# Reordering the second loop of a hybrid layer: where copies, output projection and time step stand between the turns and the product with v

## The diff under test

On ScalarE and VectorE the copies of the turned weights of half 0 go ahead of the squares and the variances of the next tile. On TensorE the time-step product and the first output part (bank 0, slices 0 to 3) go between the turns of half 1 and the product with v of half 0; the turn of the time step goes ahead of the product with v of half 1; the first part of output bank 1 is split, slices 0 and 1 ahead of the turns of o_b, queries and keys, slices 2 and 3 behind them. The last tile (end) keeps its order.

```diff
--- before.py
+++ after.py
@@ -1144,8 +1144,8 @@
                 if before is not None:
                     x1_normed(before)
                 softmax(x, 1)
+                weights_turned(x, 0)
                 squares(n)
-                weights_turned(x, 0)
                 if before is not None:
                     x1_high(before)
                     time_step(before)
@@ -1460,8 +1460,8 @@
                     ins = M(out, pT[0:R, 1, h, 0:R], vcur[0:R, :], start=False, stop=True)
                 ins.then_inc(s["pv_full"], 1)
 
-            def partial(x, n, half):
-                for k in range(4 * half, 4 * half + 4):
+            def partial(x, n, lo, hi):
+                for k in range(lo, hi):
                     if x.sample:
                         pe.wait_ge(s["w_low"], KT + k + 1)
                     for p, (y, wt) in enumerate(((oh, vh), (oh, vl), (ol, vh))):
@@ -1469,13 +1469,13 @@
                                 start=(k == 0 and p == 0), stop=(k == KT - 1 and p == 2))
                 return ins
 
-            def output_start(x, n):
+            def output_start(x, n, lo, hi):
                 if n == 0:
                     pe.wait_ge(s["oa_in"], 32 * x.t + 32)
                     since(pe, s["h2_copied"], x, 1, 2)
                 else:
                     since(pe, s["dtok_made"], x, 1)
-                partial(x, n, 0)
+                partial(x, n, lo, hi)
 
             def turn_ob(x):
                 R = x.R
@@ -1488,7 +1488,7 @@
             def output_end(x):
                 pe.wait_ge(s["ob_low"], x.t + 1)
                 for n in range(2):
-                    partial(x, n, 1).then_inc(s["out_full"], 1)
+                    partial(x, n, 4, KT).then_inc(s["out_full"], 1)
 
             def turn_x1(x):
                 R = x.R
@@ -1549,17 +1549,18 @@
                     turn_x1(before)
                 gate(n)
                 turn_weights(x, 1)
+                if before is not None:
+                    steps_in(before)
+                output_start(x, 0, 0, 4)
                 weighted(x, 0)
                 if before is not None:
-                    steps_in(before)
-                output_start(x, 0)
+                    time_step(before)
                 weighted(x, 1)
-                if before is not None:
-                    time_step(before)
-                output_start(x, 1)
+                output_start(x, 1, 0, 2)
                 turn_ob(x)
                 turn_q(n)
                 turn_k(n)
+                output_start(x, 1, 2, 4)
                 output_end(x)
 
             def end(x):
@@ -1571,9 +1572,9 @@
                 turn_weights(x, 1)
                 weighted(x, 0)
                 time_step(before)
-                output_start(x, 0)
+                output_start(x, 0, 0, 4)
                 weighted(x, 1)
-                output_start(x, 1)
+                output_start(x, 1, 0, 4)
                 turn_ob(x)
                 output_end(x)
                 turn_x1(x)
```

## What the kernel has to compute

```python
q_b = rms_norm(q_b.reshape(B, L, H_B, HD_B), g_q)
k_b = rms_norm(k_b.reshape(B, L, KVH_B, HD_B), g_k)
...
o_b = swa_prompt(q_b, k_b, v_b, sink, table)      # window 128, 8 heads of 64, softmax with a sink
o_b = o_b * jax.nn.silu(z_b)
o = jnp.concatenate([o_a, o_b], axis=-1)
return x + o @ w_out, S, k_rows, v_rows
...
h = rms_norm(x, rms_g)                             # of the next layer
z, xbc, dt = _split(h @ w_in, SPLIT_C)
dt = jax.nn.softplus(dt + dt_bias)
acum = jnp.cumsum(dt * A, axis=1)
```

## The kernel as it stood

| what | value |
|---|---|
| time, median of 3 runs | 3050.02 us (3048.14 to 3057.54) |
| the profiled execution, its time and its span | 3055.4 us, span 3053.5 us |
| TensorE matmul busy | 2790.2 us (91%) |
| TensorE weight load busy | 2321.7 us (76%) |
| VectorE busy | 1766.8 us (58%) |
| ScalarE busy | 1308.5 us (43%) |
| 832 to 916 us (two tiles): PE, DVE, ACT busy | 73.31, 40.09, 33.45 us |
| granted TensorE clock there | 1.00 |

### Its profile

How to read it: one execution, slowest core, us unless ns; L and a number is a source line. 1 busy time by engine, 2 the same in 40 slices (tenths; PEclk the granted TensorE clock), 3 DMA queues, 4 the chain that set the end, 5 groups by cost and what they waited for, 6 DMA issues and landing times. The chain is left out here.

```text
span 3053.5 us, 44872 instructions
## 1 busy us (share of the span) xinstructions
PE 2790.2 (91%) x16154; PEld 2321.7 (76%) x16154; DVE 1766.8 (58%) x4144; ACT 1308.5 (43%) x2635; POOL 45.0 (1%) x165
## 2 busy tenths in 40 slices
PE   6999997888888988499998999999998999699999
PEld 3798886566767766378886888778886888578787
DVE  3344444534444444368888788878887888632322
ACT  3455554433444334234454444544454445321211
POOL 0000000000000000000000000000000000000000
PEclk9999998999999999699998999999998999899999
DMA  5222222322222222533334333433334332154343
GB/s 190 79 88 86 88 88 85 111 78 95 87 101 100 95 81 84 170 102 97 97 101 127 102 97 97 118 115 98 98 105 152 96 96 83 42 204 144 121 145 112
DMA packets 281129, 324.89 MB, mean 106 GB/s; under 512 B 52808, under 2 KB 208971, under 8 KB 276779
## 3 DMA queue, kind: packets, MB, share of 16 engines
q1 hardware_dynamic: 279010, 317.77, 32.7%
q10 hardware_dynamic: 1992, 5.48, 0.5%
HBM read 238.89 MB, written 84.30 MB: 106 GB/s over the span
## 5 line engine op out<-in xcount | busy, mean ns | idle before, releaser
L2146 PE MATMUL bank<-h_high,wx_high 128*128 128x256 f32 (+1 forms) x1536 | 463.5, 302 | 2.4 <-DVE wx_low L2056 2.2
L2146 PE MATMUL bank<-h_high,wx_low 128*128 128x256 f32 (+1 forms) x1536 | 438.3, 285 | 0.0
L2146 PE MATMUL bank<-h_low,wx_high 128*128 128x256 f32 (+1 forms) x1536 | 437.6, 285 | 0.0
L2146 PEld LDWEIGHTS bank<-h_high,wx_high 128*128 128x128 f32 x1536 | 293.9, 191 | 24.7 <-issue 17.1
L2146 PEld LDWEIGHTS bank<-h_high,wx_low 128*128 128x128 f32 x1536 | 293.7, 191 | 17.4 <-issue 14.9
L2146 PEld LDWEIGHTS bank<-h_low,wx_high 128*128 128x128 f32 x1536 | 292.8, 191 | 0.0
L1967 DVE SCALAR_TENSOR_TENSOR conv_acc<-u,convw,conv_acc 128x256 f32<-128x256 f32 (+1 forms) x576 | 247.2, 484 | 13.4 <-ACT conv_acc L1849 11.1
L2137 PE MATMUL bank<-wz_high,h_high 128*128 128x512 f32 (+1 forms) x544 | 225.0, 414 | 4.8 <-DVE wz_low L2061 4.6
L2398 PE MATMUL bank<-wout_high,yT_high 128*128 128x512 f32 (+1 forms) x544 | 212.5, 391 | 6.7 <-DVE wout_low L2367 6.7
L2137 PE MATMUL bank<-wz_high,h_low 128*128 128x512 f32 (+1 forms) x544 | 217.2, 399 | 0.0
L2137 PE MATMUL bank<-wz_low,h_high 128*128 128x512 f32 (+1 forms) x544 | 216.7, 398 | 0.0
(11 more groups left out here) (294 smaller groups left out, 6060.5 us busy)
## 6 DMA issues: line engine op xcount, KB each, us to landing
h_high<-h1T_high_d SPq DMA_DIRECT2D x64, 512.0 KB, 6.0
h_low<-h1T_low_d SPq DMA_DIRECT2D x64, 512.0 KB, 7.0
acb<-acT SPq DMA_DIRECT2D x64, 512.0 KB, 3.8
yT_in<-yT SPq DMA_DIRECT2D x32, 1024.0 KB, 5.2
yT<-yT_t SPq DMA_DIRECT2D x64, 256.0 KB, 3.6
xin<-in_x_prompt SPq DMA_DIRECT2D x16, 512.0 KB, 3.6
h0T_high_d<-hT_high SPq DMA_DIRECT2D x16, 512.0 KB, 2.7
h0T_low_d<-hT_low SPq DMA_DIRECT2D x16, 512.0 KB, 3.5
```

The costliest lines, as they stand in the source:

```text
L2146: ins = M(out, wt[:, k, col:col + P], y[h.par][:, k, h.h0:h.h0 + h.n], start=(k == 0 and p == 0), stop=(k == KT - 1 and p == 2))
```

## Timing with the edit

The kernel needs nearly the same time, 0.24% less.

The changed kernel takes 3046.61 us (median of 12 runs, 3040.31 to 3054.29), the kernel before 3052.81 us in the same runs. The ratio is 0.9976 (95% interval 0.9966 to 0.9985): 6.2 us less. That is beyond the interval, but a third of the 18 us that were forecast. The profiled execution took 3048.28 us, with a span of 3046.4 us.

A forecast was written before the change was run, and what follows sets the result against it. TensorE was taken to bound the kernel where the change acts; 1.2 us less for each of 15 tiles is 18 us, and 3050 less 18 gives 3032 us, range 3024 to 3042.

The forecast's parts named there:

- TensorE bounds the loop, and a tile loses 1.2 us of waits: Second loop: TensorE idles 4.1 us between the turns' end and the second output sum; the last output part starts 1.2 us earlier.
- The early copies make nothing earlier by themselves, since the copy of turned x1 doesn't move: ScalarE and VectorE: half 0's copies are ready early, but turned x1's copy still ends at 860.29, the time-step product starts at 860.35.
- The copy of half 1 becomes 0.6 us later, since pT is in use until half 0's product is done: Ahead of half 1's product with v: its copy needs pT free, so starts at 867.2, 0.6 us later than 866.59.
- The output part split in two hides the wait for the low part of o: Last output part: the low part is ready at 873.8, the part starts near 874.0, so the 1.22 us oT_low wait is gone.
- 1.2 us for each tile, as time: Whole tile of the second loop: last output part starts near 874.0 instead of 875.17, 1.2 us gained in each of 15 tiles.
- The waits that go are the time that goes, and the work between them keeps its duration: Turns to last output part: wait before the time-step product grows from 0.57 to about 2.5 us; that output part still ends at 865.3.
- the strongest way to a slower kernel: 2.5 us idle lowers TensorE's clock to 1.2 GHz; time-step product and output part take 4.9 us more, about 3106 us; slower 0.04.
- The rest doesn't move: Rest of the tile, the 0.71 us wait for the exponentials included, and the other layers: no change in time.

## Review

### Why the prediction missed: the waits came out, the clock fell

**The main cause.** The measured gain is 6.2 us (3046.61 against 3052.81 us, ratio 0.9976) and not 18 us, because moving the product with v behind the output part left TensorE idle for 2.0 to 2.6 us ahead of the time-step product, and at or shortly behind the end of that idle its granted clock went to the 1.2 GHz level for part of the work. It fell in 12 of the 13 tiles from 668 us on. One fall costs 1.58 us: the time-step product and the twelve output products behind it took 6.32 us with a mean clock of 0.73, and 4.74 us in the one of these tiles with a clock of 1.00. Twelve falls are 19 us; 3046.6 less 19 is an estimate of 3027.6 us for the kernel without them, near the 3032 us that were forecast. With the idle filled by eight matmuls whose result is thrown away, and nothing else changed, the clock stayed at 1.00 over the 13 tiles and the kernel took 3032.82 us against 3057.04 us before, 0.9923.

The Trainium skill, "TensorE: Matmul & The Clock Gate", section "What's actually happening", says that the array runs at 1.2 or at 2.4 GHz, and that a unit which watches how busy it has been switches between them. The trace agrees: the mean clocks of 0.52 to 0.73 are stretches in which the low level gives way to the high one, and 1.00 stands where the idle was filled. The same page, section "HAM oscillation — how this bites in real kernels", tells of a loop that waits for transfers and loses the clock in every round, and advises to restructure such a loop so that TensorE stays warm. The waits of that loop are longer ("DMA-wait ~3-5µs") than those here; in this trace 12 of 13 tiles lost the clock behind 2.0 to 2.6 us, at 1.58 us each.

**Point by point.**

- *TensorE bounds the loop, and a tile loses 1.2 us of waits.* Right. A tile before had four waits in the part that changed, 0.57, 1.97, 0.32 and 1.22 us, 4.08 us together. After, there are two, 2.23 and 0.66 us, 2.89 us together: 1.19 us less.
- *The early copies make nothing earlier by themselves, since the copy of turned x1 doesn't move.* Right. It starts 1.94 us behind the start of the turns (850.97 less 849.03) against 2.05 us before (859.01 less 856.96), and so the time-step product had to wait.
- *The copy of half 1 becomes 0.6 us later, since pT is in use until half 0's product is done.* The cause is right: the copy is released by that product, and the wait left is 0.66 us. Counted from the start of the turns, it starts at 9.63 us before (866.59 less 856.96), at 9.93 us in the tile without a fall (1185.65 less 1175.72), and at 11.63 us in one with a fall (860.66 less 849.03): 0.3 us later by the order, and 1.7 us more with the fall.
- *The output part split in two hides the wait for the low part of o.* Right: no wait stands there any more.
- *1.2 us for each tile, as time.* Undersized where the clock holds. The tile without a fall took 39.20 us against 40.92, and with the idle filled a tile took 39.4 us. The terms that were too large: from the start of half 1's product to the next group it was 1.77 us (863.24 less 861.47) and not 1.98, for the three groups of turns 1.01 us (865.73 less 864.72) and not 1.25, and the time-step product with the output part took 4.74 us and not 4.95.
- *The waits that go are the time that goes, and the work between them keeps its duration.* This is the step that failed. The sum took the time-step product at its old 1.93 us, and with the output part behind it at 4.95 us, behind an idle four times as long (2.23 against 0.57 us); they took 3.39 and 6.32 us. The prediction named this very fall as the strongest way to a slower kernel, with 4.9 us for each tile and 3106 us, and gave a slower kernel a chance of 0.04, so the fall stood outside its sum and its range. The mechanism was right, its size was three times too large: the low level didn't last through all the work up to the end of the output part. In the tile whose product starts at 852.30 us it ended within the first output product (at 856.00 us), in the one at 1138.14 us within the fifth (at 1142.72 us), and a fall cost 1.58 us. The trace of before held a price that was not used: behind an idle of 6.18 us, eight turns took 1.96 us instead of 1.09, eight more took 1.70 us, and then the clock was full again.

```profile
641.43 1.96 PE L1449 MATMUL bank<-ident,sc 128*128 128x128 f32 x8 [6.18 <-ACT sc L1040]
643.19 1.70 PE L1497 MATMUL bank<-ident,xn_b 128*128 128x128 f32 x8
```

- *The rest doesn't move.* Not shown to better than some 3 us. From the second loop's last tile to the end of the span it is 1845.6 us before (3053.5 less 1207.88) and 1848.6 us after (3046.4 less 1197.80), 3.0 us more. Ahead of the loop, where the code is the same, it is 543.15 us before and 539.86 us after, 3.3 us less, and 539 to 544 us in the five profiled kernels. Each of these is half the size of the measured gain.

**Where the 6 us that remain come from.** In the two profiled executions the tiles in the middle give nothing: seven tiles take 286.21 us before and 285.80 us after. The loop as a whole is 6.8 us shorter (664.73 us before, 657.94 after, from first to last tile), out of few tiles: the second, third and last full tile, which have no fall at the time-step product, give 1.6, 2.3 and 1.7 us; the fourth gives 3.1 us, because in the profiled execution of before the clock fell there (0.66 from 700 to 708 us); the first is 2.3 us longer, with a mean clock of 0.82 against 0.89. That account is of one execution each. So the sign of the forecast came true, but not by its sum, which had every tile gain: with the falls the tiles in the middle gain nothing, and half of what the loop gains here is the one fall of before that is gone.

**What each part is worth.** With half 0's product with v put back ahead of the time-step product and the rest of the change kept, the kernel took 3029.82 us against 3057.04 us (0.9908), the best of all. With that move alone, on the kernel before, it took 3073.21 us (1.0053). So the split output part, the turned time step ahead of half 1's product, and the early copies carry the gain, 27 us together. The move alone costs 16 us: 0.6 us in each of 15 tiles is 9 us, and four falls of 1.6 us are 6 us. Within the changed kernel it costs more, about 21 us (0.9976 less 0.9908 of the time before), as the clock falls there in 12 tiles.

**What stays open.** What decides whether the clock falls. Behind idle times of nearly the same length ahead of the time-step product it fell in 12 of 13 tiles of the changed kernel (2.0 to 2.6 us) and in 4 of 13 of the kernel with the move alone (2.15 to 2.62 us). The kernel before idles 1.97 to 2.01 us in each of these 13 tiles, ahead of half 1's product, and the clock fell in one. The gain of each of the three kept parts by itself was not tried, nor was filler in the wait for half 1's copy in the kernel with the product put back, where 7 of 13 tiles still fall.

### What to carry to other kernels

When a reorder puts several short waits of TensorE together into one longer wait, the sum of idle time is not the price: read the granted clock and the duration of the work right behind the wait, for a few tiles, and charge one fall for each tile (here 1.58 us) as a likely case and not as a remote one. The sign in the profile is that TensorE gets busier with the same instructions (2803.7 against 2790.2 us with 16154 matmuls). Work that is ready is best kept in front of the wait for work that isn't; where nothing useful is ready, a few matmuls thrown away were worth more than the idle (0.9923 against 0.9976 of the time before).

### What the runs showed of the hardware

- Adding 2.07 us of matmuls to each tile, with their result thrown away, made the kernel faster: 0.9923 of the time before instead of 0.9976.
- The clock fell behind waits shorter than the longest of the kernel before: behind 1.73 to 1.77 us of idle in 7 of 13 tiles of the kernel with half 0's product put back, against once behind 1.99 us in the kernel before.
- At the low level the 128x512 output products start 0.43 us apart (776.98 to 777.41), at the high level 0.22 to 0.23 us (780.41 to 780.63). The Trainium skill, "TensorE: Matmul & The Clock Gate", section "Wait — 56ns, not 53.3ns?", gives 426.7 and 215.7 ns for 512 columns; the trace agrees at the low level and is a few per cent above it at the high one.
- In the changed kernel the time-step product gets shorter from tile to tile, from 3.52 us at 770.66 to 2.48 us at 1138.14, while the tile stays at 40.7 to 41.0 us as long as there is a fall. The fall doesn't get smaller, it moves: the low level begins 0.29 us behind the start of the product in the tile at 852.30 and 1.17 us behind it in the tile at 1138.14, and slows output products instead. Over these seven tiles the low stretches are 40.96 us apart ((1139.31 less 852.59) / 7) and the tiles 40.83 us ((1138.14 less 852.30) / 7). A short busy time of the one product right behind a wait is therefore no proof that the fall was small. Why the fall is gone at 1178.87 is not shown.
